# Expert rows v gathered by 16 slots of 8 tokens, five half-steps behind u in place of eight

## The edit

A group is now four half-steps, 16 slots, and v runs five half-steps behind u. The v gather has 16 slots of 8 tokens on its partitions. Since a transposition works on blocks of 32, the 16 weights (and the 16 indices) are written twice side by side, transposed, and of the two halves the one that belongs to the partition is kept by a mask of zeros and ones (`half16`): by the scale of the spreading copies for the weights, by two multiplications and an addition for the indices. Gelu, weighing and spreading run 34 times in place of 17, and the spreading has eight copies each time in place of four. Two retrieval parts of the first tile come at earlier steps. The rows of y leave in 16 KB pieces in place of 32 KB, 136 transfers in place of 68. The gathers of u and v keep their number and size, and so do the matmuls.

```diff
+        dots = pl.take(2 * 16).rearrange("p (z s) -> p z s", z=2)
+        w_two = pl.take(32).rearrange("p (e s) -> p e s", e=2)
...
-        LAG_V = 8
+        LAG_V = 5
+        GH = 4
         N_STEP = N_HALL + LAG_V + 1
-        N_Q = N_HALL // 8
+        N_G = N_HALL // GH
...
         def v_at(h):
-            if h in (V_FIRST, V_FIRST + 1):
-                return h - V_FIRST
-            return h - LAG_V if h >= LAG_V + 2 else None
+            return h - LAG_V if h >= LAG_V else None
...
-        R_SEQ = [(0, 1, 1), (0, 1, 2), (0, 1, 3), (0, 0, 4), (0, 1, 4)]
+        R_SEQ = [(0, 1, 1), (0, 0, 4), (0, 1, 2), (0, 1, 3), (0, 1, 4)]
...
-        R_AFTER = [1, 2, 4, 6, 7] + [8, 9, 10, 11, 12] + [12, 13, 14, 15, 16]
+        R_AFTER = [1, 2, 3, 4, 5] + [8, 9, 10, 11, 12] + [12, 13, 14, 15, 16]
...
-        V_FIRST = 6
+        V_FIRST = LAG_V
...
                 for k in range(4):
-                    for b in range(4):
-                        row, at = t * P + 32 * b + 8 * k, 32 * k + 8 * b
-                        sp.dma_start(o["y"][row:row + 8, :], x_sb[at:at + 8, t, :]).then_inc(s_out, 16)
+                    for e in range(8):
+                        row, at = t * P + 16 * e + 4 * k, 32 * k + 4 * e
+                        sp.dma_start(o["y"][row:row + 4, :], x_sb[at:at + 4, t, :]).then_inc(s_out, 16)
...
-                    c = 32 * ((g - H0[t]) // 8) + 8 * k + g % 8
+                    c = 16 * ((g - H0[t]) // GH) + 4 * k + g % GH
                     nc.gpsimd.indirect_dma_start(v_part(g, k), None, half_rows,
                                                  bass.IndirectOffsetOnAxis(vidx_u[:, t % 3, c:c + 1], 0),
                                                  element_offset=D).then_inc(v_loaded(g, k)[0], 16)
...
             def spread_weights(n):
-                if n < 2 or n == N_Q - 1:
-                    act.wait_ge(s_sz, 4 if n < 2 else 5)
+                if n < 2 or n >= N_G - 2:
+                    act.wait_ge(s_sz, 4 if n < 2 else 7 + n - N_G)
                 act.wait_ge(s_w8, n + 1)
                 if n >= 2:
-                    act.wait_ge(s_free, 8 * (n - 1))
-                if n < N_Q - 1:
-                    for b in range(4):
-                        r = slice(32 * b, 32 * b + 32)
-                        dst = spread_w[n % 2][r, :].rearrange("p (k c) -> p k c", k=4)[:, :, 8 * b:8 * b + 232:33]
-                        last = sc.activation(dst, w_slot[r, n % 2, :].rearrange("p (k j) -> p k j", k=4), ACT.Copy)
+                    act.wait_ge(s_free, GH * (n - 1))
+                for e in range(2):
+                    src = w_slot[:, n % 2, 16 * e:16 * e + 16].rearrange("p (k j) -> p k j", k=4)
+                    if n < N_G - 2:
+                        for b in range(4):
+                            r = slice(32 * b, 32 * b + 32)
+                            c = 8 * b + 4 * e
+                            dst = spread_w[n % 2][r, :].rearrange("p (k c) -> p k c", k=4)[:, :, c:c + 100:33]
+                            last = sc.activation(dst, src[r], ACT.Copy, scale=half16[r, e:e + 1])
...
-                if h % 8 == 7 and h // 8 < N_Q:
-                    n = h // 8
-                    act.wait_ge(s_dot, 8 * n + 8)
+                if h % GH == GH - 1 and h // GH < N_G:
+                    n = h // GH
+                    act.wait_ge(s_dot, GH * n + GH)
                     sc.activation(dots[:, n % 2, :], dots[:, n % 2, :], ACT.Gelu).then_inc(s_gl, 1)
...
-                    link(ve.transpose(ff[:, 0, sl], fa[:, 0, sl]))
+                    f3 = fa[:, 0, sl].rearrange("p (h s) -> p h s", h=2)
+                    link(ve.tensor_copy(idx_two[:, 0], f3.unsqueeze(2).to_broadcast([P, 2, 2, TOPK])))
+                    link(ve.transpose(idx_two[:, 1].rearrange("p h e s -> p (h e s)"),
+                                      idx_two[:, 0].rearrange("p h e s -> p (h e s)")))
+                    link(ve.tensor_scalar(f3, idx_two[:, 1, :, 0, :], half16[:, 0:1], 2.0, ALU.mult, ALU.mult))
+                    i3 = idx_two[:, 0, :, 0, :]
+                    link(ve.tensor_scalar(i3, idx_two[:, 1, :, 1, :], half16[:, 1:2], 2.0, ALU.mult, ALU.mult))
...
-                link(ve.tensor_tensor(dots[:, n % 2, :], dots[:, n % 2, :], gw[:, t % 2, s0:s0 + 32], ALU.mult))
+                sh = [P, 2, 16]
+                link(ve.tensor_tensor(w_two, dots[:, n % 2, :].unsqueeze(1).to_broadcast(sh),
+                                      gw[:, t % 2, s0:s0 + 16].unsqueeze(1).to_broadcast(sh), ALU.mult))
...
-                ve.transpose(w_slot[:, n % 2, :], dots[:, n % 2, :]).then_inc(s_w8, 1)
+                ve.transpose(w_slot[:, n % 2, :], w_two.rearrange("p e s -> p (e s)")).then_inc(s_w8, 1)
```

More of the change, by code:

```diff
@@ L52, in const_layout @@
     for name, n in (("ident", 128), ("ident4", 32), ("grp", 128), ("winm", 4), ("newm", 64), ("iota", 16), ("pm8", 1),
-                    ("seltok", 256), ("seltokT", 64), ("hind", 8), ("ones", 1), ("forced", NSEL), ("eps", 1),
+                    ("seltok", 256), ("seltokT", 64), ("hind", 8), ("ones", 1), ("forced", NSEL), ("eps", 1), ("half16", 2),
                     ("cos", TILES * 32), ("sin", TILES * 32), ("tri", 128), ("sblk", 128), ("hb", 32),
@@ L118, in const_array @@
     put("eps", np.full((P, 1), EPS))
+    put("half16", p[:, None] // 16 % 2 == np.arange(2)[None, :])
     return c
@@ L173, in program @@
         gw = pl.take(2 * SLOTS).rearrange("p (t s) -> p t s", t=2)
-        dots = pl.take(2 * 32).rearrange("p (z s) -> p z s", z=2)
+        dots = pl.take(2 * 16).rearrange("p (z s) -> p z s", z=2)
+        w_two = pl.take(32).rearrange("p (e s) -> p e s", e=2)
         w_slot = pl.take(2 * 32).rearrange("p (z s) -> p z s", z=2)
         alpha_p = pl.take(128)
-        pl.take(128)
         stat = pl.take(TILES * 2 * 16)
@@ L354, in program @@
         topi = pt.take(256).rearrange("p (g k) -> p g k", g=16)
-        spread_w = [arena[:, tail_at - D:tail_at], arena[:, tail_at:ring_at]]
+        spread_w = [arena[:, tail_at:tail_at + 512], arena[:, tail_at + 512:ring_at]]
+        idx_two = pt.take(128).rearrange("p (z h e s) -> p z h e s", z=2, h=2, e=2)
         assert pk.at <= mid + 8192 and pt.at <= tail_at - D
@@ L771, in rest_sync @@
                 for k in range(4):
-                    for b in range(4):
-                        row, at = t * P + 32 * b + 8 * k, 32 * k + 8 * b
-                        sp.dma_start(o["y"][row:row + 8, :], x_sb[at:at + 8, t, :]).then_inc(s_out, 16)
+                    for e in range(8):
+                        row, at = t * P + 16 * e + 4 * k, 32 * k + 4 * e
+                        sp.dma_start(o["y"][row:row + 4, :], x_sb[at:at + 4, t, :]).then_inc(s_out, 16)
             sp.wait_ge(s_fin, TILES)
             for k in range(4):
-                sp.dma_start(o["y"][SEQ + 8 * k:SEQ + 8 * k + 8, :], x_sb[40 * k:40 * k + 8, PT, :]).then_inc(s_out, 16)
+                for e in range(2):
+                    row, at = SEQ + 16 * e + 4 * k, 36 * k + 16 * e
+                    sp.dma_start(o["y"][row:row + 4, :], x_sb[at:at + 4, PT, :]).then_inc(s_out, 16)
             sp.wait_ge(s_p2w, P2W)
@@ L780, in rest_sync @@
             sp.wait_ge(s_kvo, 32)
-            sp.wait_ge(s_out, KV_OUT + 16 * (16 * PT + 4))
+            sp.wait_ge(s_out, KV_OUT + 16 * (32 * PT + 8))
         def rest_gpsimd(pool):
@@ L865, in rest_gpsimd @@
                     load_v(v_at(h))
-                if h == 8 * (N_Q - 1) + 3:
-                    pool.wait_ge(s_free, 8 * (N_Q - 2))
-                    nc.gpsimd.memset(spread_w[(N_Q - 1) % 2], 0.0).then_inc(s_sz, 1)
+                if h in (H0[PT] + GH - 1, H0[PT] + 2 * GH - 1):
+                    n = N_G - 2 + (h - H0[PT]) // GH
+                    pool.wait_ge(s_free, GH * (n - 1))
+                    nc.gpsimd.memset(spread_w[n % 2], 0.0).then_inc(s_sz, 1)
                 for n in issue.get(h, ()):
@@ L1372, in add_half @@
             def add_half(g):
-                t, n, j = half_slots(g)[0], g // 8, g % 8
+                t, n, j = half_slots(g)[0], g // GH, g % GH
                 pe_eng.wait_ge(s_sw8, n + 1)
@@ L1382, in add_half @@
                     for k in range(4):
-                        c = 32 * (8 * k + j)
+                        c = 32 * (4 * k + j)
                         last = mm(PB[c2][q32[k], :], spread_w[n % 2][:, c:c + 32],
@@ L1707, in spread_weights @@
             def spread_weights(n):
-                if n < 2 or n == N_Q - 1:
-                    act.wait_ge(s_sz, 4 if n < 2 else 5)
+                if n < 2 or n >= N_G - 2:
+                    act.wait_ge(s_sz, 4 if n < 2 else 7 + n - N_G)
                 act.wait_ge(s_w8, n + 1)
                 if n >= 2:
-                    act.wait_ge(s_free, 8 * (n - 1))
-                if n < N_Q - 1:
-                    for b in range(4):
-                        r = slice(32 * b, 32 * b + 32)
```

(54 more changed lines are left out.)

## The program it belongs to

```python
def peer_ffn(x, w_pq, sub_keys, u_tab, v_tab):
    ...
        fs, fpos = lax.top_k(cand.reshape(PEER_BLOCK, PEER_HEADS, -1), PEER_TOPK)
        eidx = jnp.take_along_axis(cidx.reshape(PEER_BLOCK, PEER_HEADS, -1), fpos, axis=-1)
        g = jax.nn.softmax(fs, axis=-1)
        u = u_tab[eidx]
        v = v_tab[eidx]
        a = jax.nn.gelu(jnp.einsum('pd,phkd->phk', xb, u).astype(jnp.float32), approximate=False)
        return jnp.einsum('phk,phkd->pd', (g * a).astype(v.dtype), v)
...
def block_tail(x, mix, w_out, ln_g, ln_b, w_pq, sub_keys, u_tab, v_tab):
    h = layer_norm(ALPHA * x + mix @ w_out, ln_g[0], ln_b[0])
    return layer_norm(ALPHA * h + peer_ffn(h, w_pq, sub_keys, u_tab, v_tab), ln_g[1], ln_b[1])
```

## Baseline

| | |
|---|---|
| time, median of 3 runs | 2120.73 us (2111.86 to 2125.69) |
| time of the profiled execution | 2114.68 us, span 2112.7 us |
| TensorE busy | 1487.3 us (70%) |
| VectorE busy | 1260.4 us (60%) |
| GpSimd busy | 1192.3 us (56%), 1134 instructions |
| ScalarE busy | 364.9 us (17%) |
| DMA | 698.20 MB, mean 330 GB/s over the span |

### Profiler output for the unedited kernel

How to read it: one execution, slowest core, us unless ns; L and a number is a source line. 1 busy time by engine, 2 the same in 40 slices (tenths; PEclk the granted TensorE clock), 3 DMA queues, 4 the chain that set the end, 5 groups by cost and what they waited for, 6 DMA issues and landing times.

```text
span 2112.7 us, 21364 instructions
## 1 busy us (share of the span) xinstructions
PE 1487.3 (70%) x7484; PEld 859.1 (41%) x7484; DVE 1260.4 (60%) x3129; ACT 364.9 (17%) x778; POOL 1192.3 (56%) x1134
## 2 busy tenths in 40 slices
PE   7999978991268487557765997999775772663334
PEld 6544656691024143223543775777332340120000
DVE  3542683358889788765467777776444554537441
ACT  1221333110012022110010221212230510010000
POOL 0000000027777777776767676777677675667774
PEclk9999978895556666688987999999897986886657
DMA  4212873268999999999999999999999999999997
GB/s 147 81 45 100 46 261 110 102 258 287 354 388 380 388 372 363 397 413 383 398 405 410 368 411 411 405 410 397 403 409 410 410 411 415 405 410 392 409 375 281
DMA packets 204409, 698.20 MB, mean 330 GB/s; under 512 B 38224, under 2 KB 52240, under 8 KB 195920
## 3 DMA queue, kind: packets, MB, share of 16 engines
q0 software_dynamic: 161504, 604.58, 73.4%
q1 hardware_dynamic: 42800, 92.27, 13.4%
HBM read 690.38 MB, written 10.55 MB: 332 GB/s over the span
## 4 chain that ended last, share of the span: by engine, by line
POOL 34%; PE 30%; DMA 13%; issue 12%; DVE 8%; ACT 2%; SPq 1%; DVEq 0%; ACTq 0%; POOLq 0%
PE bank L877 19%; POOL arena L849 18%; POOL arena L834 16%; DMA arena<-in_uv,arena 11%; PE bank L2204 8%; PE bank L889 2%; DMA arena<-in_kwin 1%; DVE arena L2112 1%; ACT arena L1407 1%; SPq L2179 1%; POOL arena L813 1%; DVE arena L1771 1%; DMA arena<-in_kslc,arena 1%; DVE arena L2498 1%; DMA arena<-in_w_pq 1%
## 5 line engine op out<-in xcount | busy, mean ns | idle before, releaser
L877 PE MATMUL bank<-arena 128*32 128x512 f32 (+12 forms) x5682 | 1115.9, 550 | 550.1 <-DMA arena<-in_uv,arena 465.5
L877 PEld LDWEIGHTS bank<-arena 128*32 128x32 f32 (+3 forms) x5682 | 610.7, 166 | 1013.8 <-issue 903.2
L2112 DVE CUSTOM_DVE_ANT_0 arena<-arena 128x1024 f32<-128x1024 f32 x544 | 653.5, 1224 | 440.6 <-DMA arena<-in_uv,arena 431.0
L834 POOL DMA_INDIRECT arena<-in_uv,arena x544 | 576.2, 1059 | 336.6 <-issue 161.8
L849 POOL DMA_INDIRECT arena<-in_uv,arena x544 | 573.2, 1054 | 238.9 <-issue 158.1
L2204 PE MATMUL bank<-arena 128*128 128x272 f32 (+7 forms) x960 | 254.9, 455 | 18.7 <-DMA arena<-in_xT 7.9
L2204 PEld LDWEIGHTS bank<-arena 128*128 128x128 f32 (+2 forms) x960 | 151.8, 186 | 118.1 <-issue 85.1
L1407 ACT ACTIVATE arena<-bank 128x512 f32<-128x512 f32 (+5 forms) x228 | 110.4, 518 | 318.9 <-PE bank L889 270.0
L790 POOL MEMSET arena<- 64x1024 f32 x2 | 1.9, 946 | 276.1 <-DVE arena L2666 276.0
L889 PE MATMUL bank<-arena 128*128 128x128 f32 (+2 forms) x736 | 120.2, 304 | 33.7 <-DMA arena<-in_kwin 10.3
L889 PEld LDWEIGHTS bank<-arena 128*128 128x128 f32 (+2 forms) x736 | 89.3, 156 | 88.2 <-issue 28.5
(11 more groups left out here) (254 smaller groups left out, 765.3 us busy)
## 6 DMA issues: line engine op xcount, KB each, us to landing
arena<-in_w_pq SPq DMA_DIRECT2D x10, 2048.0 KB, 11.1
arena<-in_uv,arena POOLq DMA_INDIRECT x1088, 8.4
arena<-in_w_out SPq DMA_DIRECT2D x6, 2048.0 KB, 12.1
arena<-in_w_in SPq DMA_DIRECT2D x5, 2048.0 KB, 7.4
arena<-in_w SPq DMA_DIRECT2D x4, 2048.0 KB, 12.1
arena<-in_w_pq SPq DMA_DIRECT2D x8, 1024.0 KB
arena<-in_xT SPq DMA_DIRECT2D x2, 1088.0 KB, 7.6
out_y<-arena SPq DMA_DIRECT2D x68, 32.0 KB
```

Source lines behind the costliest of these rows:

```text
L834: nc.gpsimd.indirect_dma_start(u_ring[buf(h, r)], None, half_rows, bass.IndirectOffsetOnAxis(eidx_u[:, t % 2, s0 + r:s0 + r + 1], 0))\
L877: return te.matmul(out, l, r, start=start, stop=stop)
L2112: last = ve.tensor_tensor_reduce(out=u_ring[b], in0=u_ring[b], in1=x_sb[:, t, :], scale=1.0, scalar=0.0, op0=ALU.mult, op1=ALU.add, accum_ ...
```

## A guess before measuring

Taking gathers on the DMA engines as the bound, it summed about 9 us in front plus up to 2 at the end, less 1.3 for writes and about a microsecond per early retrieval, to about 8 us: 2112 us, range 2098 to 2127.

## On the chip

New time over old: 1.0075, so slower.

The changed kernel takes 2135.19 us (median of 8 runs, 2126.53 to 2142.16), the kernel before, run with it, 2118.01 us (8 runs, 2107.21 to 2127.19): a ratio of 1.0075, 95% interval 1.0055 to 1.0096. By the ratio that is 16 us slower; the medians differ by 17 us. The profiled execution took 2139.29 us, its span is 2137.5 us, so it is one of the longer ones of its kernel, as that of the kernel before (span 2112.7 us) is one of the shorter ones; differences between these two traces add up to 25 us, not to 16. A difference of a few microseconds in one place of one pair of traces is within what two executions differ by.

What follows compares the result with a forecast made beforehand.

Steps and rivals of the forecast that it cites:

- The bound: From about 450 us on, gathers bind the kernel; eight of 524 KB take 10.2 us at 410 GB/s, bytes unchanged.
- The front: Three u-only half-steps before v starts, about 8 us each in place of 5.1, become full ones: about 9 us won.
- The end: Three v-only half-steps, about 5.1 us each, go into full ones; up to 2 of 3 us idle DMA time won.
- the fourth tile's copy: Near the end, around 2050 to 2075 us: the copy now falls where u still streams, winning up to 2 us.
- the last writes: At the very end, eight y writes in place of four cost 1.3 us more.
- The small work: Gelu, weighing and spreading twice as often come off the path: ScalarE has room, sums follow spreading by two steps.
- The strongest way to slower: Doubled small work on VectorE and ScalarE delays sums and GpSimd's issue: 17 us more, near 2135 us.
- nothing is won in the middle: Steady part with u and v: DMA is full at 410 GB/s and bytes are unchanged, so no gain there.

## Looking back

### Why the prediction was wrong

**The bound was right.** The gathers bind the kernel from 450 us on, eight gathers of 524 KB take 10.2 us at 410 GB/s, and the bytes did not change. Any time is won or lost as idle time of the DMA engines.

**The front gave what was forecast.** I took the u-only half-steps in front as 8 us in place of 5.1, for three of them 9 us. The first v gather now comes 52 us after the first u gather (502.84 against 450.51 us), before 65 us (512.68 against 448.17 us), and the DMA share at 496 to 520 us rose from 0.70 and 0.78 to 0.93. From the first u gather to that of half-step 16 the changed kernel takes 154.8 us, before 151.3 us, with three more v half-steps in it, worth 15.3 us: a gain of 12 us in this pair of traces, of 8 to 10 us in those of the two kernels with parts of the small work left out, and of 6 us in that of the kernel with the swap told below.

**The end gave less.** I gave it up to 2 us, for the fourth tile's copy falling where u still streams, less 1.3 us for the last writes. From the first u gather of the last half-step to the end it is 12.0 us shorter (82.2 to 70.2 us), where three v half-steps less are 15.3 us: a loss of 3 us. GpSimd still waited once 3.65 us for TensorE there (before 4.65 and 3.01 us). The writes did what was forecast (2.62 us for eight, 1.29 us for four).

**The small work, as far as it was tested, was rightly taken as off the path.** The strongest way to slower had 17 us for the doubled Gelu, weighing and spreading, and about 2135 us: the right time for the wrong reason. With half of the spreading left out the kernel took 2134.98 us, with the old index work 2134.50 us, against 2135.19 us. Taking 42 us of ScalarE's busy time or 13 us of VectorE's away bought nothing. The doubled Gelu and weighing were in every kernel with groups of four, also in the one that the swap below brought back to the time of before.

**The step that failed is "nothing is won in the middle", taken to mean that nothing is lost there either.** I counted the lag as half-steps moved from the ends to the middle. So the ends of the tiles had no term in the sum and no rival. The lag also moves, in every engine's fixed list of steps, the ends of the tiles, from steps 41, 73 and 105 to 38, 70 and 102. At a tile end TensorE did the step's other matmuls first and only then, once ScalarE had copied the sum out, added the half-step that frees v rows; GpSimd, which issues in order, waits for that and issues no u gathers either. At the end of the second tile it waited 9.15 us, and the DMA share fell to 0.42 and then 0.53 in the 12 us from 1282 us on. At the end of the third it waited 7.10 us, and 0.67 is left from 1684 to 1702 us. Between the same gathers the kernel took 8.9 and 6.4 us more than before.

**Shown as the main cause by one swap.** With the copy and the add placed ahead of the step's other work, and nothing else changed, the kernel at a lag of five took 2119.63 us, 1.0005 of the kernel before (0.9987 to 1.0022): the 16 us are gone, and both stretches fill up (1.01) and are 5.8 and 3.4 us shorter than in the changed kernel. The same swap in the kernel before, with its lag of eight, changed nothing (2118.44 us, 1.0004), though it took GpSimd's wait at the end of the second tile from 6.95 to 0.40 us. The traces place 9 of the 16 us in the two stretches; the rest is within what single traces differ by. Not tried was the swap with groups of four at a lag of eight, so the stalls are put down to the shift by their place, and not by a run that moves the lag alone.

**Why the old steps were cheap (read from the traces).** Before, GpSimd waited at the end of the second tile too, 6.95 us until 1306.73 us, and at the end of the third hardly at all, 1.08 us. The timeline of the kernel before, a load of weights that SyncE issued in the first of these waits, the wait itself, and that at the end of the third tile:

```profile
1302.88 0.33 SPq L746 DMA_DIRECT2D arena<-in_w  x1
...
1306.73 0.97 POOL L849 DMA_INDIRECT arena<-in_uv,arena  x1 [6.95 <-PE bank L877]
...
1699.02 0.94 POOL L849 DMA_INDIRECT arena<-in_uv,arena  x1 [1.08 <-PE bank L877]
```

The same places of the changed kernel, the load long after its stall:

```profile
1287.64 1.87 POOL L852 DMA_INDIRECT arena<-in_uv,arena  x1 [9.15 <-PE bank L881]
...
1320.63 0.33 SPq L747 DMA_DIRECT2D arena<-in_w  x1
...
1694.16 0.94 POOL L852 DMA_INDIRECT arena<-in_uv,arena  x1 [7.10 <-PE bank L881]
```

Windows of the kernel before over the wait at the end of the second tile:

```profile
1296.00:1302.00 6.00, 6.00 (x29) 5.23 (x28) 5.53 (x11) 3.02 (x5) 3.17 (x3) 1.00 1.03 408
1302.00:1308.00 6.00, 6.00 (x40) 2.09 (x39) 5.63 (x10) 1.28 (x1) 0.97 (x1) 1.00 1.05 427
```

The wait is 2 us shorter than in the changed kernel, and the DMA engines had a weight load of 2 MB for it, 5 us of work at 410 GB/s. In the changed kernel that load is issued at 1320.63 us. So the wait most likely cost nothing before since other bytes happened to be due in it. With groups of four and a lag of eight it was the same: a wait of 7.54 us until 1305.93 us, the load issued at 1302.08 us, and the stretch stayed full (1.02). No run moved the load by itself. With a lag of six (steps 71 and 103) the kernel still took 2137.69 us, with a DMA share of 0.96 and 0.95 in the two stretches, so one block of other work ahead of the add is enough; my guess that it took the two blocks of step 70 fell. Nor does the number of blocks decide: step 105 of the kernel before has two, and the wait there was the 1.08 us. What makes one tile end cheap and another dear was not isolated.

**What stays open.** With the stalls gone, the kernel should be 4 to 9 us faster than before, for the 6 to 12 us that the front gained, less 2 to 3 us at the end, and it is equal to it. Between the u gathers 120 and 128 the kernel with the swap takes 103.5 us against 97.4 us before, and the changed kernel 103.9 us. The kernel with groups of four and a lag of eight has 101.2 us there, and the kernel before with the swap 97.9 us, so most of this goes with the groups, not with the lag; what makes it was not tried. The kernel with groups of four and a lag of eight took 2135.06 us without the first tile-end stall and with the second nearly gone, and lost 8.2 us at its end (82.2 to 90.4 us), where v gathers are alone and GpSimd waits 3 to 5 us three times, before twice. So the groups of four can cost as much at other places, and why they do was not found.

### What to carry to other kernels

A change of a pipeline's lag moves every event that is tied to it, the rare ones (ends of tiles, copies of accumulators) included, against all that is woven into the same in-order lists; go through those places one by one, and put what frees a producer's buffer ahead of work that nobody waits for. A wait that costs nothing may be covered by a transfer that is due in it by chance (here likely, not shown), so ask of every covered wait what covers it and whether the change moves that. An undoing that gives the same time as the change is no proof that the undone part was harmless: compare the traces cut at equal work before believing it.

### What the runs showed of the hardware

That a v wait stops u gathers as well is the in-order issue of one engine: in the timeline of the changed kernel GpSimd issues no gather between those at 1277.55 and 1287.64 us. The Trainium skill, "Trainium Architecture — The Big Picture", section "Inside one NeuronCore", says that the engines have instruction streams of their own and meet only at semaphores; the traces agree, and show the price of it (9.15 us) where one stream feeds two rings of buffers.

The outstanding gathers cover only part of such a wait: after the last issue (1277.55 us) the DMA share stayed at 1.02 until 1282 us, and was 0.42 in the next 6 us. GpSimd takes 0.94 us for a gather of 524 KB and 0.30 us to the next, 1.24 us, against 1.28 us that the transfer takes at 410 GB/s. By these numbers it issues hardly faster than the DMA engines move, so it fills an emptied queue only slowly.

A gather's issue sometimes takes twice as long (in the changed kernel 1.99 us at 520.21 us, in place of 0.94). The Trainium skill, "DMA: Bandwidth & Descriptors", section "SWDGE vs HWDGE vs iDMA", says that GpSimd writes descriptors to rings in SBUF and that VectorE locks GpSimd out of them while it runs in its 2-port mode. The traces have the long issues, and no run here tells whether that is their cause.
